# Down weights of the expert loop issued by the scalar engine on a queue of its own

## What was changed

The 4 MB load of down weights leaves the program of the sync engine and enters that of the scalar engine, at the head of each step of its loop. Its condition, `expert_used >= 24b + m - 6` with `m = 6j + 8`, and its target slots and semaphore stay as they were. In the scalar engine's program it stands behind the previous step's copy of bank 2, which waits for `expert_used >= 6(i-1) + 10`. `load_wide`, for gate and up, stays with the sync engine.

```diff
-            def load_downs(b, m, e):
-                sp.wait_ge(expert_used, 24 * b + m - 6)
-                to, arrived = pair_of(b, m)
-                sp.dma_start(to, w_down[0, e, :, :].rearrange("(q p j) n -> p q (j n)", q=2, j=4)
-                             ).then_inc(arrived, 16)
...
                 for j in range(STEPS):
                     for h in range(2):
                         load_wide(b, 6 * j + 4 + 2 * h, (STEPS * b + j + 1) % E, h)
-                    load_downs(b, 6 * j + 8, (STEPS * b + j) % E)
...
+            def load_downs(b, m, e):
+                act_e.wait_ge(expert_used, 24 * b + m - 6)
+                slot = MOE_SLOT[(m - 2) % 8]
+                _, arrived, _ = expert_unit(b, m)
+                act_e.dma_start(ring[:, slot:slot + 2, :],
+                                w_down[0, e, :, :].rearrange("(q p j) n -> p q (j n)", q=2, j=4)
+                                ).then_inc(arrived, 16)
+
             with act_e.Fori(OPEN_BLOCKS, middle + 1) as b:
                 for j in range(STEPS):
+                    load_downs(b, 6 * j + 8, (STEPS * b + j) % E)
                     step(b, j, STEPS * b + j, True, True, True, True)
```

## The program it belongs to

```python
def run_block(args):
    tok, g, e = args
    xb = xf[tok]
    hgu = xb @ w_gu[e] + b_gu[e]                 # w_gu[e]: 1024 x 2048
    glu, lin = jnp.split(hgu, 2, axis=-1)
    glu = jnp.minimum(glu, SWIGLU_LIMIT)
    lin = jnp.clip(lin, -SWIGLU_LIMIT, SWIGLU_LIMIT)
    act = glu * jax.nn.sigmoid(SWIGLU_ALPHA * glu) * (lin + 1.0)
    y = act @ w_down[e] + b_down[e]              # w_down[e]: 1024 x 1024
    return y.astype(jnp.float32) * g[:, None]
```

## The kernel as it stood

| what | value |
|---|---|
| median of 3 runs | 1245.99 us (1244.46 to 1246.85) |
| the profiled execution's own time | 1244.49 us |
| its span in the profile | 1242.7 us |
| granted TensorE clock, mean | 0.997 |
| PE (matmuls) busy | 1207.9 us, 97% |
| ACT busy | 290.4 us, 23% |
| DMA read from HBM | 453.30 MB |
| 4 MB loads of gate and up, of down | 40, 20 |

### Profiler output for the unedited kernel

The page is one execution under the profiler, slowest core; times in us unless marked ns, Lnnn a source line. Parts: engine busy times, 40 slices in busy tenths (PEclk is TensorE's granted clock), DMA queues, the critical chain, the costliest instruction groups (busy, mean ns, idle before and its releaser), DMA issues.

```text
span 1242.7 us, 14844 instructions
## 1 busy us (share of the span) xinstructions
PE 1207.9 (97%) x6150; PEld 595.2 (48%) x6150; DVE 425.2 (34%) x782; ACT 290.4 (23%) x478; POOL 10.2 (1%) x23
## 2 busy tenths in 40 slices
PE   8999999999999999999999999999999999999996
PEld 8989998988533333333333333333333333333332
DVE  7656657655322222222222222232222222222222
ACT  6796464554311000011010000010000100000002
POOL 0011000000000000000000000000000000000000
PEclk9999999999999999999999999999999999999999
DMA  9453445875699999999999999999999999999996
GB/s 347 163 178 129 143 180 219 282 285 204 271 429 428 426 429 427 428 431 432 427 426 430 430 430 432 432 432 431 429 432 429 433 427 433 430 427 425 427 429 253
DMA packets 47900, 456.04 MB, mean 367 GB/s; under 512 B 4208, under 2 KB 4592, under 8 KB 28528
## 3 DMA queue, kind: packets, MB, share of 16 engines
q1 hardware_dynamic: 47856, 455.41, 88.3%
HBM read 453.30 MB, written 1.05 MB: 366 GB/s over the span
## 4 chain that ended last, share of the span: by engine, by line
PE 70%; DMA 27%; DVE 2%; ACT 1%; SPq 0%; issue 0%; DVEq 0%
PE bank L982 25%; DMA ring<-in_w_down 13%; DMA ring<-in_w_gate_up 12%; PE bank L1008 12%; PE bank L565 6%; PE bank L567 6%; PE bank L566 6%; PE bank L943 3%; PE bank L927 3%; PE bank L936 1%; DMA ring<-in_w_in 1%; PE bank L955 1%; PE bank L972 1%; PE bank L998 1%; PE bank L1042 1%; DVE ring_split L1500 1%
## 5 line engine op out<-in xcount | busy, mean ns | idle before, releaser
L982 PE MATMUL bank<-ring,scr 128*64 128x512 f32 x1888 | 417.9, 595 | 8.2 <-DMA ring<-in_w_gate_up 7.9
L982 PEld LDWEIGHTS bank<-ring,scr 128*64 128x64 f32 x1888 | 130.4, 137 | 277.8 <-issue 258.7
L1008 PE MATMUL bank<-ring,scr 128*64 128x512 f32 x896 | 204.6, 598 | 6.8 <-DMA ring<-in_w_down 6.8
L1886 DVE TENSOR_TENSOR xs<-bank,xs 128x512 f32<-128x512 f32 x120 | 77.3, 686 | 340.0 <-PE bank L943 340.0
L1381 ACT ACTIVATE scr<-scr 128x512 f32<-128x512 f32 x31 | 19.5, 630 | 527.0 <-DVE scr L1909 527.0
L1500 DVE TENSOR_TENSOR ring_split<-ring,ring_split 128x1024 fp32r<-128x1024 f32 x87 | 105.3, 1222 | 47.4 <-ACT ring_split L1143 46.5
L1008 PEld LDWEIGHTS bank<-ring,scr 128*64 128x64 f32 x896 | 61.0, 136 | 112.2 <-issue 106.2
L1143 ACT ACTIVATE ring_split<-ring 128x1024 fp32r<-128x1024 f32 x87 | 91.4, 1058 | 70.9 <-PE bank L567 64.8
L1909 DVE TENSOR_SCALAR scr<-bank 128x512 f32<-128x512 f32 x32 | 22.1, 692 | 208.2 <-PE bank L982 201.4
L565 PE MATMUL bank<-hT_split,ring_split 128*128 128x256 f32 x320 | 90.8, 284 | 0.7 <-ACT ring L1157 0.6
L566 PE MATMUL bank<-xn_split,ring_split 128*128 128x256 f32 x320 | 90.4, 282 | 0.0
(11 more groups left out here) (276 smaller groups left out, 1091.6 us busy)
## 6 DMA issues: line engine op xcount, KB each, us to landing
ring<-in_w_gate_up SPq DMA_DIRECT2D x40, 4096.0 KB, 29.7
ring<-in_w_gate_up SPq DMA_DIRECT2D x42, 2048.0 KB, 18.2
ring<-in_w_down SPq DMA_DIRECT2D x20, 4096.0 KB, 31.2
ring<-in_w_down SPq DMA_DIRECT2D x19, 2048.0 KB, 20.9
ring<-in_w_in SPq DMA_DIRECT2D x9, 2048.0 KB, 8.6
ring<-in_w_mem_kv SPq DMA_DIRECT2D x4, 2048.0 KB, 8.0
extra<-in_w_gate_up SPq DMA_DIRECT2D x3, 2048.0 KB, 16.2
spare<-in_w_gate_up SPq DMA_DIRECT2D x3, 2048.0 KB, 17.6
```

The costliest lines, as they stand in the source:

```text
L982: ins = pe.matmul(bank[k // 2][SLOTS * (k % 2):SLOTS * (k % 2) + SLOTS, :], xe[:, (j + 1) % 2, 2 * (q % 2) + r, q // 2, :], w[:, r, HALF * ...
L1008: ins = pe.matmul(bank[2][SLOTS * h:SLOTS * h + SLOTS, :], actT[:, P * r + SLOTS * q:P * r + SLOTS * q + SLOTS], w[:, r, HALF * h:HALF * h ...
L1886: ins = dve.tensor_tensor(part, bank[b + h][:, :], part, ALU.add)
```

## Expected

The prediction took the DMA engines, at 432 GB/s and 29.2 us a step, to bound the loop. Down weights landing 0.9 us late in each of 20 steps added 18 us, giving 1264 us, range 1243 to 1325.

## Timing with the edit

The kernel now needs 21.0% more time.

The changed kernel takes 1507.36 us (1503.58 to 1509.8, median of 4 runs) against 1245.49 us in the same series: a ratio of 1.2103, 95% interval 1.2089 to 1.2117, so 262 us slower. The forecast was 1264 us.

What follows compares the result with a forecast made beforehand.

Steps and rivals of the forecast that it cites:

- The DMA engines set the pace, and there is no gain, as no byte is removed: Loop: DMA engines move 432 GB/s without a gap; the change removes no byte, so no gain worth naming; faster 0.12.
- the 29.2 us of a step: Loop: time from one down issue at 835.88 to the next at 865.10; one expert's loads need 29.1 us.
- The down load is issued 11.6 us later, behind the copy of bank 2: Scalar engine's program: down issue moves from 835.88 to about 847.5, behind the copy at 846.53.
- 20.2 us to its use: Down load: time left from the later issue at about 847.5 to the use at 867.7.
- The two queues share the engines equally by bytes: DMA queues: down load beside gate and up loads needs 19.4 us, 21.1 with start and landing.
- The down weights then land 0.9 us late: Each loop step: a load of 21.1 us against 20.2 us available lands 0.9 us late.
- the loop grows by 18 us: Loop of 20 steps: the lateness in each step adds 18 us, to 1264 us.
- The 1.7 us for starting and landing: Down load: time to start and land, estimated from 31.2 us less three loads of 9.7, rounded down.
- If single packets alternate: DMA queues: 32 KB against 16 KB packets give down a third, 29.1 us instead of 19.4; about 1458 us.
- the 212 us of this sum: Loop, alternating packets: growth behind about 1458 us, with 9.7 us more in each of 20 steps than equal shares.
- The lateness returns in each step: Loop: the next down issue hangs on the end of the late matmuls, so 0.9 us recurs in 20 steps.

## Review

### Why the prediction was wrong

The main cause of the 262 us is a loop of waits that feeds itself: the down load leaves late, shares the DMA engines with loads of twice its packet length, gets a third of them and takes 31.7 us; TensorE waits 12.1 to 12.8 us for it in 19 of 20 steps and 5.35 us in the last (239.7 us in all, 6.8 before), and only the matmuls that it holds up permit the next issue. That each of the two parts is needed was shown by taking one away at a time: the late issue kept on one queue gave 1252.2 us, the second queue kept with an early issue 1250.8 us, against 1507.4 for both and 1245.6 for the kernel before. That the share goes by packet length was shown by other layouts of the weights, in kernels that compute other numbers and serve for their time alone.

Point by point:

- *The DMA engines set the pace, and there is no gain, as no byte is removed.* Right in that there is no gain: they moved 432 GB/s without a gap, and no variant was faster than the kernel before. But the 29.2 us of a step, read at 836 to 865 us, hold only for the second half of the loop. The first nine steps took 27.7 us each, without a wait for weights: TensorE set the pace there, and the down load landed 17.3 us behind its issue in the first step, 30.7 us in the tenth and 31.7 us from the eleventh on, when the lead was used up.
- *The down load is issued 11.6 us later, behind the copy of bank 2, which leaves 20.2 us to its use.* Right in the mechanism, a little generous in size. In the changed kernel the issue comes 0.3 to 0.6 us behind the start of that copy, and one at 866.10 us was followed at 885.60 by TensorE wanting the weights, 19.5 us later. With down packets of 32 KB one issue at 837.40 us was followed at 856.58, 19.2 us later.
- *The two queues share the engines equally by bytes, so the load takes 21.1 us.* The equal share is the step that failed. The engines took one packet of each queue in turn: 191 packets of either in 20 us, 3.13 MB of down and 5.73 MB of gate and up. The load took 31.7 us. With the packets made equally long, by lengthening those of down or by shortening those of gate and up, it took 22.9 and 23.1 us, and the kernel 1333.0 and 1345.5 us; with the ratio turned round, 19.3 us and 1255.4 us.
- *The down weights then land 0.9 us late, and the loop grows by 18 us.* This was too small even for equal shares, as the two kernels with equal packets show: both lie above the stated range of 1243 to 1325 us. With down packets of 32 KB the load took 1.8 us more than 21.1, and the weights were wanted 1.0 us sooner than 20.2 us after the issue, so the 19 waits were 3.7 us on average in place of 0.9, 71.2 us in all. The down matmuls took 37.1 us more on top. The 1.7 us for starting and landing were also taken wrongly from their own figures: 31.2 less three times 9.7 is 2.1, with which the same sum gives 1272 us.
- *If single packets alternate, down gets a third and the time is about 1458 us.* This was the right mechanism, named and put aside, and outside the stated range. Its price was still 49 us too low. Most of that is a term that no step had: in the waits TensorE's granted clock fell to 0.50 and stayed there into the matmuls that followed. The down matmuls took 247.9 us in place of 204.6, 43.3 us more. The waits for weights, down and gate and up together, grew by 224.7 us, near the 212 us of this sum.
- *The lateness returns in each step.* Right. The 20 down issues stand 42.3 us apart on average (570.2 to 1373.6 us), against 28.5 us before (558.1 to 1098.9 us), together 262.6 us more between first and last. The parts of a step agree: 27.7 us of TensorE without a wait, about 12.3 us of wait and 2.2 us for the clock make 42.2 us. A load that is waited for in one step isn't caught up in the next, since its issue hangs on its own use. The DMA engines idle while the down matmuls run (no byte moved from 857 to 861 and from 862 to 866 us), and that time is lost, because they have none to spare.

The two lengths stood in the code, as two layouts: `(q p j) n -> p q (j n)` gives a partition two separate runs of 16 KB, `(p j) n -> p (j n)` one of 32 KB. The prediction had read them and worked out the third; what it lacked was a reason to believe in the half.

What stays open: a down load took 4 to 6 us more from issue to landing than its 4.19 MB need at the rate that its queue had in one stretch of the loop (31.7 us against 26.8 at 156 GB/s in the changed kernel, 22.9 against 19.2 at 218 with down packets of 32 KB, 23.1 against 18.9 at 221 with gate and up packets of 16 KB, 19.3 against 13.7 at 306 with both); no run shows what this is made of. Nor does one show what decides whether a wait of about 3 us is followed by slow matmuls: of the seven waits of 2.6 to 3.0 us with two queues and an early issue, three were. And the last 5 us of that kernel are not traced to one cause: waits for down weights are 13.3 us longer than before and the down matmuls 6.3 us, waits ahead of the gate and up matmuls 7.8 us shorter, together 11.8 us, where the span grew by 6.6 us.

### What to carry to other kernels

A second queue brings no bandwidth where the engines are already full; it changes who is served first. On one queue a late load still lands in order, here after 20.2 us; beside another queue its share went, in these kernels, by the ratio of packet lengths, so count the bytes of one contiguous run on each queue before dividing the rate. When a load moves to another engine's program, look at which wait there stands ahead of it: if that wait is for the use of the load before, any lateness comes back in every turn, and a TensorE that waits for some microseconds can pay a second time through its clock (43.3 us here).

### What the runs showed of the hardware

- The share of the DMA engines between two queues went by equal counts of packets in all four kernels with a late issue on the second queue (gate and up to down): 191 to 191, 76 to 80, 179 to 189, 108 to 112, with runs of 32 and 16 KB in each of the four pairings. The Trainium skill, in DMA: Bandwidth & Descriptors, section Queues, rings and completion order, states such turns by packet. The runs here agree, in the packets that the profile counts, and there a run of 32 KB is one packet just as one of 16 KB is: the 20 down loads are 5440 packets in runs of 16 KB and 2880 in runs of 32 KB, 16 for each load besides the runs.
- The sum of both queues' rates in flight was that of one: 443 GB/s over 870 to 890 us of the changed kernel, against 432 before. The Trainium skill, in DMA: Bandwidth & Descriptors, section Issuing engines are not separate DMA queues, says that loads issued by different engines end up on the same 16 DMA engines. The trace agrees: the second queue added next to nothing to the rate.
- With down packets of 32 KB a wait of 3.44 us of TensorE was followed by 16 matmul records that took 6.51 us, at a clock of 0.52 over 6 us of them; at a clock of 1.00 the same 16 take 3.65 us. Waits of 12.59 and 12.41 us in the changed kernel cost about as much, 5.37 and 6.58 us for 3.65. So the clock's price did not grow with the length of the wait, but a wait near 3 us did not always have one: each of the 20 waits of the changed kernel did, 17 of 19 with down packets of 32 KB, and 3 of 7 with two queues and an early issue. The waits for down weights in the loop of the kernel before, all under 1 us, had none (204.6 us of down matmuls, clock 0.997).
